# Loading and turning the first activations by halves of their columns, in a hybrid decoder layer on one core

### What does this kernel compute?

```python
def hybrid_mixer(x, w_in, b_in, pool_w, pool_scale, lru_conv_w, lru_conv_b, ...):
    z = x @ w_in + b_in                      # 1024 -> 8192 columns
    z_pool, z_lru, z_b, z_c, z_h, z_gate = jnp.split(z, SPLIT_POINTS, axis=-1)
    y_pool = multiscale_pool(z_pool, pool_w, pool_scale)
    y_lru = rg_lru(z_lru, ...) @ lru_w_out
    y_conv = gated_short_conv(z_b, z_c, z_h, sconv_w, sconv_w_out)
    gates = jax.nn.sigmoid(z_gate).reshape(bsz, s, N_BRANCH, D_MODEL)
    merged = (gates[:, :, 0] * y_pool + gates[:, :, 1] * y_lru + gates[:, :, 2] * y_conv)
    return merged @ w_mix_out

def reference(x, mem, ...):
    x = layer_norm(ALPHA * x + hybrid_mixer(x, ...), ...)
    x = layer_norm(ALPHA * x + memory_cross_attention(x, mem, ...), ...)
    x = layer_norm(ALPHA * x + swiglu(x, ...), ...)
    return x
```

### What does the change do?

x is loaded in eight pieces of 128 tokens by 512 channels, in the order of `X_HALVES`: the first channel half of token tiles 0 and 1, the first weight half in two pieces, the first channel half of tiles 2 and 3, the second channel half of tiles 0 and 1, the second weight half in two pieces, and the second channel half of tiles 2 and 3. Each piece is turned with four transposes into one bank. The `lru` product goes by weight half first and token half second, its sums held open in PSUM across both; the pieces from the third on are turned between these products. ACT keeps the first two copies into `tf` after the fourth split and the other six after the eighth, ahead of the high part of `pool0`.

```diff
...
@@ -441,6 +444,16 @@
             n = 2 if name in ("pool_w", "ri") else 4
             return w_slot(w, "A", a_step(i, name), 256 * n).rearrange("p (k n) -> p k n", k=n)
+        X_HALVES = ((0, 0), (1, 0), (2, 0), (3, 0), (0, 1), (1, 1), (2, 1), (3, 1))
+        X_BANK = (2, 3, 4, 5, 6, 7, 2, 3)
+        def piece(w, n, part):
+            return w_slot(w, "A", n)[:, 512 * part:512 * (part + 1)]
+        def raw_piece(n, part):
+            return raw[:, 0, 1024 * n + 512 * part:1024 * n + 512 * (part + 1)]
         def l_bank(i):
             return (0, 6)[i % 2]
...
@@ -658,14 +671,27 @@
                                   lru_w_i[0].rearrange("h p n -> p h n")[:, 2 * i:2 * i + 2, :])):
                     sp.dma_start(dst, src).then_inc(small_in, 16)
-            for t in range(TT):
-                sp.dma_start(act32[:].rearrange("p k s -> p (k s)")[:, t * D:(t + 1) * D],
-                             x[0, t * P:(t + 1) * P, :]).then_inc(x_in[t], 16)
-                if t == 1:
-                    a_load(quarter(0), "lru", 0, 0, a_in[0])
-                if t == 2:
-                    a_load(quarter(1), "lru", 0, 1, a_in[1])
-            sp.wait_ge(x_in[TT - 1], 16)
+            def x_load(n):
+                t, half = X_HALVES[n]
+                sp.dma_start(act32[:].rearrange("p k s -> p (k s)")[:, t * D + half * HALF:t * D + (half + 1) * HALF],
+                             x[0, t * P:(t + 1) * P, half * HALF:(half + 1) * HALF]).then_inc(x_in[n], 16)
+            def piece_load(n, part):
+                sp.dma_start(quarter(n)[:, 2 * part:2 * part + 2, :],
+                             half_cols(GROUP["lru"], 0, n)[:, 2 * part:2 * part + 2, :]).then_inc(
+                                 (piece_in[n], a_in[n])[part], 16)
+            for n in (0, 1):
+                x_load(n)
+            piece_load(0, 0)
+            piece_load(0, 1)
+            for n in (2, 3, 4, 5):
+                x_load(n)
+            piece_load(1, 0)
+            piece_load(1, 1)
+            for n in (6, 7):
+                x_load(n)
+            sp.wait_ge(x_in[7], 16)
             a_load(quarter(2), "pool", 0, 0, a_in[2])
             a_load(quarter(3), "pool", 0, 1, a_in[3])
             a_load(wx[:, W21], "h", 0, 0, a_in[4 + W21])
...
@@ -908,40 +934,49 @@
                     nc.tensor.transpose(ps[:, 7, 0:P], ident[:], ident[:])
             keep_busy(14)
-            def turn_x(t):
-                pe.wait_ge(x_in[t], 16)
-                turn(x_nat0, t, 2 * t)
-            for t in range(TT - 1):
-                turn_x(t)
-                keep_busy(4)
-            def half_tokens(phase, unit, bank, part, between):
+            def turn_x(n):
+                t, half = X_HALVES[n]
+                pe.wait_ge(x_in[n], 16)
+                if n >= 6:
+                    pe.wait_ge(x_first.sem, x_first.done(n - 6))
+                for q in range(4):
+                    k = 4 * half + q
+                    last = nc.tensor.transpose(ps[:, X_BANK[n], q * P:(q + 1) * P],
+                                               x_nat0[:, t, k * P:(k + 1) * P], ident[:])
+                last.then_inc(xt_full.sem, 1)
+            turn_x(0)
+            keep_busy(4)
+            turn_x(1)
+            keep_busy(4)
+            def first_half_unit(half, part, between):
                 tokens = slice(part * SEQ // 2, (part + 1) * SEQ // 2)
-                for half in range(2):
-                    s = 2 * unit + half
-                    if part == 0:
-                        weights_ready(phase, 0, s)
-                    h_, l_ = (w_slot(w, "A", s).rearrange("p (k n) -> p k n", k=4) for w in (wh, wl))
-                    for l in range(2):
-                        for k in range(4):
-                            kk = 4 * half + k
-                            last = mm3(ps[:, bank + l, tokens],
-                                       h_[:, k, l * P:(l + 1) * P], l_[:, k, l * P:(l + 1) * P],
-                                       xT_h[:, kk, tokens], xT_l[:, kk, tokens], kk == 0, kk == KT - 1)
-                    if part == 1:
-                        last.then_inc(weights_used.sem, 1)
-                    if (part, s) in between:
-                        between[(part, s)]()
+                h_, l_ = (w_slot(w, "A", half).rearrange("p (k n) -> p k n", k=4) for w in (wh, wl))
+                for l in range(2):
+                    for k in range(4):
+                        if part == 0 and l == 0 and k == 0:
+                            pe.wait_ge(piece_lo.sem, piece_lo.done(half))
+                        if part == 0 and l == 0 and k == 2:
+                            weights_ready("A", 0, half)
+                        kk = 4 * half + k
+                        last = mm3(ps[:, l, tokens], h_[:, k, l * P:(l + 1) * P], l_[:, k, l * P:(l + 1) * P],
+                                   xT_h[:, kk, tokens], xT_l[:, kk, tokens], part == 0 and kk == 0,
+                                   part == 1 and kk == KT - 1, shared=True)
+                    if l in between:
+                        between[l]()
+                if part == 1:
+                    last.then_inc(weights_used.sem, 1)
             def turn_par():
-                pe.wait_ge(x_first.sem, x_first.done(2 * TT - 1))
+                pe.wait_ge(x_first.sem, x_first.done(2))
                 pe.wait_ge(rows_in_act, 3 * 16)
                 pe.wait_ge(rows_in, 5 * 16)
-                nc.tensor.transpose(ps[:, 7, 0:P], rows[:, 0, :], ident[:])
-                nc.tensor.transpose(ps[:, 7, P:P + 32], rows[0:32, 1, :],
+                nc.tensor.transpose(ps[:, 4, 0:P], rows[:, 0, :], ident[:])
+                nc.tensor.transpose(ps[:, 4, P:P + 32], rows[0:32, 1, :],
                                     ident[0:32, 0:32]).then_inc(par_full.sem, 1)
             def half_unit(i, name, bank):
...
@@ -961,15 +996,24 @@
                 low, mid = l_bank(i), m_bank(i)
                 if i == 0:
+                    pe.wait_ge(xt_lo.sem, xt_lo.done(1))
+                    first_half_unit(0, 0, {0: lambda: turn_x(2), 1: lambda: turn_x(3)})
+                    turn_x(4)
                     pe.wait_ge(xt_lo.sem, xt_lo.done(3))
-                    pe.wait_ge(x_first.sem, x_first.done(1))
-                    half_tokens("A", 0, low, 0, {(0, 0): lambda: turn_x(TT - 1)})
-                    pe.wait_ge(xt_lo.sem, xt_lo.done(2 * TT - 1))
-                    half_tokens("A", 0, low, 1, {(1, 0): turn_par})
+                    first_half_unit(0, 1, {0: lambda: turn_x(5)})
+                    turn_x(6)
+                    turn_x(7)
+                    pe.wait_ge(xt_lo.sem, xt_lo.done(5))
+                    first_half_unit(1, 0, {})
+                    turn_par()
+                    pe.wait_ge(xt_lo.sem, xt_lo.done(7))
+                    first_half_unit(1, 1, {})
                 else:
                     pe.wait_ge(i_full.sem, i_full.done(i * 2 - 1))
                     half_unit(i, "lru0", low)
                     half_unit(i, "lru1", low)
+                if i == 0:
+                    pe.wait_ge(x_first.sem, x_first.done(2 * TT - 1))
                 half_unit(i, "pool0", A_POOL)
                 half_unit(i, "pool1", A_POOL)
                 if i:
...
@@ -1430,24 +1474,42 @@
                 act.wait_ge(*a_ready(i, name))
                 nc.scalar.activation(a_slot(wh, i, name), a_src(i, name), ACT.Copy).then_inc(w_hi.sem, 1)
-            def keep_first(t):
-                for half in range(2):
-                    act.wait_ge(xt_lo.sem, xt_lo.done(2 * t + half))
-                    nc.scalar.activation(tf[:, (TF11, TF21, TF12, TF22)[t // 2 * 2 + half], :, t % 2 * P:(t % 2 + 1) * P],
-                                         ps[:, 2 * t + half, :].rearrange("p (k q) -> p k q", k=4),
-                                         ACT.Copy).then_inc(x_first.sem, 1)
-            turned(0, 0, 0, xT_h, P)
+            def turned_first(n):
+                t, half = X_HALVES[n]
+                act.wait_ge(xt_full.sem, xt_full.done(n))
+                nc.scalar.activation(xT_h[:, 4 * half:4 * half + 4, t * P:(t + 1) * P],
+                                     ps[:, X_BANK[n], :].rearrange("p (k q) -> p k q", k=4),
+                                     ACT.Copy).then_inc(xt_hi.sem, 1)
+            def keep_first(n):
+                t, half = X_HALVES[n]
+                act.wait_ge(xt_lo.sem, xt_lo.done(n))
+                nc.scalar.activation(tf[:, (TF11, TF21, TF12, TF22)[t // 2 * 2 + half], :, t % 2 * P:(t % 2 + 1) * P],
+                                     ps[:, X_BANK[n], :].rearrange("p (k q) -> p k q", k=4),
+                                     ACT.Copy).then_inc(x_first.sem, 1)
+            def piece_high(n, part):
+                act.wait_ge((piece_in[n], a_in[n])[part], 16)
+                nc.scalar.activation(piece(wh, n, part), raw_piece(n, part),
+                                     ACT.Copy).then_inc((piece_hi, w_hi)[part].sem, 1)
```

(57 more changed lines are left out.)

### What did one profiled run look like?

One profiled execution on the slowest core, in us unless ns is written; L12 is line 12 of the kernel. 1 busy time (PEld: TensorE's weight loads), 2 busy tenths in 40 slices (PEclk: granted clock), 3 DMA queues, 4 the chain that ended last, 5 costly groups with the idle time before them and its releaser, 6 DMA issues.

```text
span 1017.9 us, 15708 instructions
## 1 busy us (share of the span) xinstructions
PE 998.7 (98%) x6460; PEld 910.0 (89%) x6460; DVE 715.7 (70%) x893; ACT 501.7 (49%) x710; POOL 49.6 (5%) x47
## 2 busy tenths in 40 slices
PE   8999999999899999999999999999999999999997
PEld 8888889898899998888889998889999999988885
DVE  5979797896898876455765554679878878742336
ACT  6573737556575663223544442457454554532232
POOL 1010000101000000000310000040000000000000
PEclk9999999999999999999999999999999999999999
DMA  8043433316233353225163331233424332333212
GB/s 311 28 157 107 145 109 124 120 62 199 91 106 105 104 178 114 102 82 207 49 201 124 124 125 42 83 104 105 125 84 125 107 101 83 128 122 117 89 42 83
DMA packets 91397, 117.46 MB, mean 115 GB/s; under 512 B 3244, under 2 KB 82240, under 8 KB 91328
## 3 DMA queue, kind: packets, MB, share of 16 engines
q1 hardware_dynamic: 87648, 103.82, 31.6%
q0 software_dynamic: 3536, 12.61, 3.5%
q10 hardware_dynamic: 144, 0.05, 0.0%
HBM read 111.23 MB, written 5.24 MB: 114 GB/s over the span
## 4 chain that ended last, share of the span: by engine, by line
PE 82%; DVE 9%; ACT 6%; issue 3%; POOL 0%; DVEq 0%; ACTq 0%; POOLq 0%
PE ps L867 27%; PE ps L869 27%; PE ps L868 27%; DVE wl L1989 1%; DVE v L2039 1%; PE ps L896 1%; ACT wh L1487 1%; ACT wh L1431 1%; DVE xnat L1971 1%; DVE o L2170 1%; DVE wl L2183 0%; DVE xT_l L1921 0%; ACT ps L1417 0%; PE ps L1184 0%; POOL wl L818 0%
## 5 line engine op out<-in xcount | busy, mean ns | idle before, releaser
L867 PE MATMUL ps<-xT_h,wh 128*128 128x256 f32 (+1 forms) x512 | 170.6, 333 | 3.1 <-DVE wl L1989 1.5
L868 PE MATMUL ps<-xT_l,wh 128*128 128x256 f32 (+1 forms) x512 | 169.8, 332 | 0.0
L869 PE MATMUL ps<-xT_h,wl 128*128 128x256 f32 (+1 forms) x512 | 169.7, 332 | 0.0
L1913 DVE TENSOR_TENSOR wl<-raw,wh 128x1024 fp32r<-128x1024 f32 x58 | 70.5, 1223 | 112.9 <-ACT wh L1375 112.9
L1375 ACT ACTIVATE wh<-raw 128x1024 fp32r<-128x1024 f32 x66 | 69.2, 1060 | 151.6 <-PE ps L869 143.5
L2183 DVE TENSOR_TENSOR wl<-raw,wh 128x1024 fp32r<-128x1024 f32 x72 | 87.5, 1223 | 56.8 <-ACT wh L1487 56.5
L1487 ACT ACTIVATE wh<-raw 128x1024 fp32r<-128x1024 f32 x72 | 75.4, 1057 | 101.6 <-PE ps L869 65.1
L867 PE MATMUL ps<-wh,st_h 128*128 128x512 f32 x304 | 118.8, 391 | 0.0
L869 PE MATMUL ps<-wh,st_l 128*128 128x512 f32 x304 | 118.3, 389 | 0.0
L868 PE MATMUL ps<-wl,st_h 128*128 128x512 f32 x304 | 118.3, 389 | 0.0
L867 PEld LDWEIGHTS ps<-xT_h,wh 128*128 128x128 f32 x512 | 96.3, 188 | 13.0 <-issue 1.7
(11 more groups left out here) (302 smaller groups left out, 2420.8 us busy)
## 6 DMA issues: line engine op xcount, KB each, us to landing
raw<-in_w_in SPq DMA_DIRECT2D x42, 512.0 KB, 3.9
raw<-in_ffn_w_down SPq DMA_DIRECT2D x11, 1024.0 KB, 4.9
raw<-in_ffn_w_gate SPq DMA_DIRECT2D x20, 512.0 KB, 4.0
wx<-in_w_in SPq DMA_DIRECT2D x16, 512.0 KB, 4.6
gb<-in_ffn_w_up SPq DMA_DIRECT2D x10, 512.0 KB, 4.1
raw<-in_ffn_w_up SPq DMA_DIRECT2D x10, 512.0 KB, 4.5
raw<-in_lru_w_out SPq DMA_DIRECT2D x8, 512.0 KB, 3.5
raw<-in_sconv_w_out SPq DMA_DIRECT2D x8, 512.0 KB, 3.4
```

Source lines behind the costliest of these rows:

```text
L867: nc.tensor.matmul(dst, st, mv_, start=start, stop=False, skip_group_check=shared)
L868: nc.tensor.matmul(dst, st, mv_lo_part, start=False, stop=False, skip_group_check=shared)
L869: return nc.tensor.matmul(dst, st_lo_part, mv_, start=False, stop=stop, skip_group_check=shared)
L1913: nc.vector.tensor_tensor(w_slot(wl, phase, s, size), src, w_slot(wh, phase, s, size).bitcast(F32), ALU.subtract).then_inc(w_lo.sem, 1)
```

### How long did it take before?

| | before |
|---|---|
| time, median of 3 (lowest to highest) | 1020.75 us (1012.27 to 1020.95) |
| profiled execution: time | 1019.84 us |
| profiled execution: span | 1017.9 us |
| PE busy in the span | 998.7 us (98%) |
| DVE busy | 715.7 us (70%) |
| ACT busy | 501.7 us (49%) |
| granted TensorE clock, mean | 0.996 of full speed |

### What happened to the run time?

The kernel now needs 0.6% more time.

The kernel takes 1025.37 us after the change (median of 6, 1023.64 to 1025.83) and 1020.73 us before (median of 6, 1012.27 to 1020.95): 4.6 us more, ratio 1.006, 95% interval 1.0031 to 1.009.

The account below looks back on a forecast made before the run. TensorE was taken to bound the whole kernel except its first 50 us, where the starts of products and block sums matter; 1020.75 plus 3 us of block-sum delay gave 1023.75, rounded to 1023.5 us, range 1014.5 to 1028.

Parts of the forecast that it names:

- The start of the products comes forward: On PE at the kernel's start: first product at about 9.4 us, 2.6 us earlier, after a half tile and half weight piece.
- The gain is eaten by transposes and a wait: Six pieces turned between lru products and a wait of about 1 us for splits: lru product ends about 0.6 us later.
- The copies end later: Last pieces turned at about 18.8 us, six ScalarE copies into tf take 3.1 us; block sum at about 22.5, 3.8 late.
- VectorE has little slack, so that most of the delay reaches PE: Behind the first block sum: most of the 3.8 us delay becomes a longer PE wait and carries to the end.
- The size: Whole kernel: 1020.75 + 3 = 1023.75 us, rounded to 1023.5; within 1% given 0.92.
- most of 3.8: The part of the block sum's 3.8 us delay that becomes PE wait, entered in the sum as 3 us.
- The way to the other side: Products start earlier, VectorE absorbs the delay in idle places, PE keeps 2.5 us: 1018 us; faster by over 1% given 0.04.
- the spread of the times before: Times of the kernel before spread over 8.7 us, so the median can fall to about 1014 us by that alone.

### Why was the prediction right?

The change makes the kernel slower by 4.6 us (1020.73 to 1025.37 us, ratio 1.006, interval 1.0031 to 1.009). The main cause is that ScalarE's copies of x into tf end 3.5 us later, so that the VectorE chain behind them (the block sums, and the low parts of the weights) opens 3.5 us later. The products P1, P5 and P6 follow each other on PE; PE's wait ahead of P6, for ScalarE's copy of P1's result, grows from 2.3 to 5.6 us, and P6 starts at 47.08 us in place of 43.56. From there on the shift stays: the last step of the first layer norm (the layer norm step below) first starts at 494.8 us in place of 491.4.

The strongest sign is a distance. From the start of the second block sum on VectorE to the start of P6 on PE it took this long, in us:

| kernel | second block sum | P6 | distance | last lru product starts on PE | layer norm step |
|---|---|---|---|---|---|
| changed, last pieces turned early, first block sum waits for four copies only | 21.51 | 42.93 | 21.42 | 23.43 | 490.7 |
| before | 22.15 | 43.56 | 21.41 | 24.56 | 491.4 |
| changed, last pieces turned early | 22.72 | 44.12 | 21.40 | 23.63 | 491.9 |
| changed, four copies moved forward | 23.74 | 45.15 | 21.41 | 23.63 | 492.9 |
| before, five more copies on ScalarE | 24.20 | 45.61 | 21.41 | 24.14 | 493.9 |
| changed, second profile | 25.09 | 46.51 | 21.42 | 23.66 | 495.5 |
| changed | 25.67 | 47.08 | 21.41 | 24.35 | 494.8 |

The distance is the same within 0.02 us in all seven, while the start of the last lru product, which says how far PE has come, moves by 1.1 us without an order that P6 would follow. PE's earlier work doesn't decide when P6 starts; the chain does.

- **The start of the products comes forward.** Forecast at 9.4 us in place of 12.01; it was 8.88. Right. The forecast called the eight transposes of 1.97 us in the profile of before cold; the granted clock there is 1.00 (4.7 to 6.7 us), so what made them slow isn't shown.
- **The gain is eaten by transposes and a wait.** Forecast: the lru product ends 0.6 us later. It ended 0.2 us earlier (its last product started at 24.35 us in place of 24.56); the wait for the split was 0.98 us for the forecast 1. So 2.9 of the 3.1 us were eaten, and the sign of the rest was missed. It didn't matter: the pool0 products behind it started 0.1 us later all the same (24.77 against 24.67), and P6 follows the chain.
- **The copies end later.** Forecast: the last two pieces of x turned at about 18.8 us, six copies of 3.1 us in a row, and a first block sum at 22.5 us. The copies took 3.05 us, and the sum started at 22.26. The hit is partly luck: the pieces were turned at 17.46, 1.3 us sooner than forecast, and the copies began 1.6 us behind that, at 19.07, where the forecast leaves 0.6, because ScalarE first splits both pieces (1.09 us, from 18.10 on). With four of the six copies moved forward the sum started 1.9 us earlier, and P6 and the layer norm step 1.9 us earlier as well.
- **VectorE has little slack, so that most of the delay reaches PE.** In fact all of it did: 3.5 us at the first sum, 3.5 at the second and 3.5 at P6. In the kernel before, with nothing but five more copies on ScalarE, the sum came 2.05 us late, P6 2.05 us late, and the kernel took 3.0 us longer (1015.40 against 1012.42 us). That shows the mechanism without any of the change's loads and transposes.
- **The size.** Forecast 3 us, measured 4.6. The term "most of 3.8" was set at 3 where 3.5 arrived. In the two profiled executions the change costs 3.8 us (1019.84 to 1023.64): 3.4 are there at the layer norm step and still at the start of the last step of the third one (1018.2 against 1014.8), and about half a microsecond comes behind it, where the span goes on for 3.7 us in place of 3.1. The second profile of the changed kernel is of a longer execution (1025.52 us, 5.7 more than before's): 4.1 us at the layer norm step, 1.1 in the feed-forward stage and 0.5 at the end. Of the 4.1, 1.3 are a term that wasn't priced: how much of the stretch at half clock behind the long wait falls on products differs from one execution to the next (3.3 us in the first profile, 6.0 in the second, 3.4 in that of before), and half of it is lost, 1.7, 3.0 and 1.7 us. The range, 1014.5 to 1028 us, would have held a gain of 6 us too, so it is the profiles and not the time that bear out the mechanism.
- **The way to the other side**, products early and the delay absorbed, didn't come about: VectorE absorbed nothing. The forecast also feared the spread of the times before; the median before stayed where it was.

The copy that PE waits for had its data 7 us before it ran: the last product of P1 starts at 38.48 us, the copy at 46.19, behind a split (the rounding to a high part), two reads of PSUM and another split on ScalarE. The Trainium skill, page "PSUM — Partial Sum Buffer", section "Engine vs sequencer instructions", says that the queues of ScalarE and VectorE are strictly first in, first out. The trace agrees: the copy runs at 46.19 us, right after the instruction ahead of it, and no earlier.

About 1 us stays open. Measured against executions of before at the same pace of the feed-forward stage (last section), each kernel took longer than its profile shows at the layer norm step: the changed kernel 4.6 to 4.9 us where the profiles show 3.4 and 4.1; with four copies moved forward 3.0 to 3.8 where it shows 1.5; with the last pieces turned early 1.2 to 1.5 where it shows 0.5; with the first block sum waiting for four copies only 0.1 to 2.65 where it shows a gain of 0.7. The kernel before with five more copies has such a rest too (3.0 to 3.2 for 2.5).

The profiles show two places for a part of it. From the last start of the third layer norm's last step to the end of the span it takes 3.6 to 3.7 us in the first three of these kernels (in both profiles of the changed one) and 3.1 to 3.2 in the last two and in before; why is open. And the feed-forward stage, from the last step of the second layer norm to that of the third, took 341.0 us in the second profile of the changed kernel and 341.1 with the first block sum waiting for four copies only, where before, the first profile of the changed kernel and the one with the last pieces turned early took 339.9 to 340.0; as the two profiles of the changed kernel differ by it, it goes with the execution, or with the chip, and not with the kernel. The kernel whose first block sum waits for four copies only has the change's loads and, in another order, its transposes, and was still 0.8 us ahead of before at the end of the second layer norm (673.36 against 674.16 us): up to there the split loads and transposes cost nothing that the profile shows. What remains of the rest wasn't traced to a place.

### What carries over to other kernels?

When work is brought forward on the engine that is the bound, look for the wait that ends last behind it and ask which engine's queue it comes from: here PE could start 3.1 us earlier and gained nothing, since P6 waits for a VectorE chain that opens with the last small copy. Where a loop is cut into pieces, copies that were spread among the steps shouldn't be gathered at the end; ScalarE stood idle for 1.2 to 2.5 us at a time between the splits, and four copies fitted there. A quick test for such a chain is to delay it in the kernel before, with everything else left alone.

### What did the runs show of the hardware?

The half-speed stretch that follows a wait isn't lost by its length but by the part of it in which products run. In the first profile after, the granted clock is 0.50 (1.2 GHz) from 44 us on, while PE still waits until 47.08, and only 3.3 us of products are hit; in the second one the clock falls later, and products run at half speed for 6.0 us. The Trainium skill, page "TensorE: Matmul & The Clock Gate", section "Terms", prices the time at the lower clock as that time multiplied by 1 − K/N, where K of every N clock pulses are passed on, so half of it here. That holds for the part under products, by these two profiles: P6 starts 0.6 us earlier in the second, the layer norm step 0.7 us later, and half of the 2.7 us between 3.3 and 6.0 makes up the difference. Over the whole stretch, waiting included, it would be an estimate too high for the first one.

The same products ran at two paces in the feed-forward stage, which accounts for most of the 6 to 8.5 us by which the times of every kernel part. From the last step of the second layer norm to that of the third it took 332.9 us in two of the seven profiles and 339.9 to 341.1 in the other five. In the same 40 us, at a granted clock of 1.00, the kernel before (1019.84 us when profiled) made 342 products and the changed kernel with four copies moved forward (1014.64 us) 356. The stretch from 760 to 800 us (length, PE busy and products, clock, DMA share, GB/s):

```profile
760.00:800.00 40.00, 40.00 (x342) 1.00 0.35 106
```

```profile
760.00:800.00 40.00, 40.00 (x356) 1.00 0.37 106
```

Neither the clock nor the DMA share tells the two apart. Every kernel was seen with times of both kinds, the changed one only in its later executions; what sets the pace wasn't looked for.
